# Weights laid out in blocks, w_in cast into the ring and used from there, nine key slots, convolutions first, in a hybrid decoder layer on eight cores

**Trace summary.** How to read it: one execution, slowest core, us unless ns; L and a number is a source line. 1 busy time by engine, 2 the same in 40 slices (tenths; PEclk the granted TensorE clock), 3 DMA queues, 4 the chain that set the end, 5 groups by cost and what they waited for, 6 DMA issues and landing times.

```text
span 2971.7 us, 46224 instructions; the slowest of 8 cores (2952.1 to 2971.7 us)
## 1 busy us (share of the span) xinstructions
PE 2243.5 (75%) x14451; PEld 1377.7 (46%) x14573; DVE 1880.9 (63%) x3147; ACT 1524.7 (51%) x2707; POOL 1144.0 (38%) x916
## 2 busy tenths in 40 slices
PE   1454788888787888766869797988788887883967
PEld 0342546464544535324447464646363644531525
DVE  1138175878789899894003648497979899899000
ACT  3233555555555555534555555555565555543541
POOL 1024344444363514422325353535252442512533
PEclk9875898989898988987979898989989898896988
DMA  9899956555445535332456565545453544431346
GB/s 290 271 275 176 214 178 202 175 195 174 163 151 177 167 110 187 126 107 79 144 168 203 188 206 178 198 172 192 169 185 128 188 138 140 160 107 64 135 149 206
DMA packets 159632, 507.58 MB, mean 171 GB/s; under 512 B 15521, under 2 KB 45217, under 8 KB 156322
## 3 DMA queue, kind: packets, MB, share of 16 engines
q1 hardware_dynamic: 148354, 489.42, 49.5%
q0 software_dynamic: 11040, 15.21, 3.3%
HBM read 480.45 MB, written 42.99 MB: 176 GB/s over the span
## 4 chain that ended last, share of the span: by engine, by line
PE 43%; DVE 23%; ACT 11%; issue 8%; DMA 6%; POOL 5%; SPq 2%; DVEq 0%; ACTq 0%; POOLq 0%
DVE arena L1271 15%; PE be L828 9%; PE be L815 7%; PE be L550 6%; DVE arena L1238 4%; DMA arena<-x 3%; PE be L793 3%; PE al L651 3%; PE be L613 2%; DMA arena<-wblk 2%; PE al L667 2%; PE al L648 2%; PE be L734 2%; DVE arena L1278 1%; POOL arena L1447 1%
## 5 line engine op out<-in xcount | busy, mean ns | idle before, releaser
L1271 DVE TENSOR_SCALAR_CACHE_REDUCE arena<-arena 128x384 int8<-128x384 f32 (+6 forms) x728 | 1045.5, 1473 | 0.8 <-issue 0.8
L1238 DVE SCALAR_TENSOR_TENSOR arena<-arena 128x512 f32<-128x512 f32 (+3 forms) x320 | 348.4, 1097 | 565.1 <-ACT arena L972 542.2
L815 PE MATMUL be<-arena 128*128 128x256 bf16 x4096 | 509.4, 283 | 26.1 <-ACT arena L1128 19.4
L828 PE MATMUL be<-arena 128*128 128x512 bf16 x1993 | 476.9, 384 | 8.5 <-DMA arena<-wblk 4.7
L985 ACT ACTIVATE arena<-al 128x1024 bf16<-128x1024 f32 x272 | 277.8, 1021 | 376.1 <-PE al L651 248.5
L1447 POOL TENSOR_TENSOR arena<-arena 128x512 bf16<-128x512 f32 x256 | 304.4, 1194 | 428.6 <-ACT arena L1128 428.3
L815 PEld LDWEIGHTS be<-arena 128*128 128x128 bf16 x4096 | 405.7, 101 | 114.6 <-issue 50.1
L828 PEld LDWEIGHTS be<-arena 128*128 128x128 bf16 x2048 | 203.0, 99 | 250.3 <-issue 23.8
L550 PE MATMUL be<-arena 128*128 128x256 bf16 x2048 | 267.6, 295 | 16.9 <-DMA arena<-wblk 15.5
L1128 ACT ACTIVATE arena<-be 128x512 f32<-128x512 f32 x256 | 153.0, 598 | 179.1 <-PE be L815 166.4
L550 PEld LDWEIGHTS be<-arena 128*128 128x128 bf16 x2048 | 215.6, 106 | 62.9 <-issue 18.6
(11 more groups left out here) (182 smaller groups left out, 3250.4 us busy)
## 6 DMA issues: line engine op xcount, KB each, us to landing
arena<-wblk SPq DMA_DIRECT2D x752, 512.0 KB, 4.6
arena<-x SPq DMA_DIRECT2D x64, 512.0 KB, 4.7
arena<-w_up SPq DMA_DIRECT2D x16, 1024.0 KB, 11.8
out<-arena SPq DMA_DIRECT2D x32, 512.0 KB, 3.0
...
wblk<-arena SPq DMA_DIRECT2D x16, 512.0 KB, 12.3
wblk<-w_down POOLq DMA_DIRECT2D x16, 512.0 KB, 49.9
...
```

Source lines behind the costliest of these rows:

```text
L815: mm = e.matmul(out=bb(k % 2)[:, f * 256:(f + 1) * 256], lhsT=wv[:, kc, f * 128:(f + 1) * 128], rhs=hnT[:, kc, :], start=(kc == 0), stop=( ...
L828: mm = e.matmul(out=bb(2 * a + nh), lhsT=aT[:, 4 * fg + f4, a * 128:(a + 1) * 128], rhs=w[:, f4, :], start=(fg == 0 and f4 == 0), stop=(fg ...
L1238: e.scalar_tensor_tensor(out=Sc, in0=rr[n % 2][:, half, 0:wd], scalar=wI[p % 2][:, a, h:h + 1], in1=pert[:, c:c + wd] if h == 0 else Sc, o ...
L1271: e.tensor_scalar(out=junk8[:, a, 0:n], in0=S2[:, a, 0:n], scalar1=thr[:, a:a + 1], scalar2=None, op0=ALU.is_ge, op1=ALU.add, accum_out=cn ...
```

**Starting point.**

- median of 3 runs: 2974.5 us (2973.12 to 3102.39)
- profiled execution: 2973.28 us
- its span, slowest core (6): 2971.7 us
- spans of the eight cores: 2952.1 to 2971.7 us
- mean granted clock: 0.874 to 0.880
- PE, DVE, ACT, POOL busy: 75%, 63%, 51%, 38%
- moved by DMA: 507.58 MB, mean 171 GB/s

**Reference program.**

```python
D_MODEL, BATCH, SEQ, TOPK_MAX, CHUNK, CONV_WIDTH = 1024, 16, 2048, 256, 128, 4
u = rms_norm(h, norm_pre_mix)
q, k, v, qi, ki, wi, z, xbc, dt = split(u @ w_in)        # 2636 columns
ki = layer_norm(ki)
score[t, s] = sum_h wi[t, h] * relu(qi[t, h] . ki[s])     # causal
idx = top_k(score, 256)                                   # 256 keys for each query
attn = softmax(q . k[idx] / 8 + rel_bias) @ v[idx]        # 8 heads, 2 kv heads
xbc = silu(conv4(xbc) + conv_b)                           # depthwise, causal
ssd = mamba2_scan(xbc, dt, z)                             # chunks of 128, gated RMSNorm
h = h + rms_norm(concat(attn, ssd) @ w_out, norm_post_mix)
f = square(relu(rms_norm(h, norm_pre_mlp) @ w_up)) @ w_down
out = h + rms_norm(f, norm_post_mlp)
```

**Patch.**

- The host hands all weights over as 47 blocks of 128x2048 fp32, in the order of the blocks in wblk. Loads, stores and casts move whole blocks.
- w_in: SP loads a block, VectorE scales and casts it straight into the ring (one TENSOR_TENSOR with the gains broadcast, in place of ScalarE's casts), TensorE uses it there for pair 0, and SP stores it to wblk for later pairs. There is no meeting of the engines, and x is loaded first. w_up and w_out go through the same kind of multiplication.
- kT, kiT and v1 have nine slots. Only p = 0 is `first`; pair 8 is ordered like any other. The memset of H moves to X 0 on POOL. A score matmul that would run over the end of the slots is cut in two.
- The tail: S 0 to 3, then X 19, A 0 and 1, S 4 and 5, then O 0 to 3 and A 2 to 8, O 4, A 9 to 11, O2. Its norms in O are computed for each half by itself. The copy of Hbf moves from X 8 to X 9.
- The fp32 scratch of the key norm (kiraw, kicen, kirs) shares bytes with yoff_sb and t2_sb, which adds waits on `a_kiT` in X 2 and X 4.

```diff
-    kT = take(BF16, [128, L])
+    kT = take(BF16, [128, L + 256])
...
+    kiraw, kicen, kirs = flat(yoff_sb)[:, 0:256], flat(yoff_sb)[:, 256:512], flat(t2_sb)[:, 0:256]
...
+    def slot(p):
+
+        return (p % NPS + NPS * (p // NPS)) % (NPS + 1)
...
     def first(p):
-        return p < NP and p % NPS == 0
+        return p == 0
...
     def s_mix(po, pa):
         o, a, t = cut("O", po, 5), cut("A", pa, 13), cut("O2", po, 2)
-        return a[0:2] + o[0:4] + a[2:8] + o[4:5] + a[8:11] + t + a[11:13]
+        return o[0:4] + a[2:9] + o[4:5] + a[9:12] + t[0:1] + a[12:13] + t[1:2]
+
+    def s_third(ps, po, pa):
+
+        return (cut("S", ps, 4) + s_X(po, 19, 20) + cut("A", pa, 2) + cut("S", ps, 6)[4:5]
+                + weave(cut("S", ps, 6)[5:6], s_mix(po, pa)))
...
-            order += cut("F", p - 2, 1) + s_X(p - 1, 19, 20)
-            order += weave(cut("S", p, 6), s_mix(p - 1, pa)[0:9]) + s_mix(p - 1, pa)[9:]
+            order += cut("F", p - 2, 1) + s_third(p, p - 1, pa)
...
         def weights():
             n = taken[0]
             taken[0] += 1
-            pe.wait_ge(d_w[n % N_RING], 16 * (n // N_RING + 1))
+            if n < N_IN_BLK:
+                pe.wait_ge(v_in, n + 1)
+            else:
+                pe.wait_ge(d_w[n % N_RING], 16 * ring_loads(n))
...
             elif k == 2:
+                act.wait_ge(a_kiT, keyed_before(p))
                 act.wait_ge(p_yoff, u + 1)
...
+            for n in range(N_IN_BLK):
+                dve.wait_ge(d_in32[n % NIN32], 16 * (n // NIN32 + 1))
+                if n >= N_RING:
+                    dve.wait_ge(blocks[n - N_RING][1], blocks[n - N_RING][2])
+                    dve.wait_ge(d_in16[n % N_RING], in_stores(n))
+                e.tensor_tensor(out=ring[n % N_RING].rearrange("p (a b) -> p a b", a=8),
+                                in0=in_stage[n % NIN32].rearrange("p (a b) -> p a b", a=8),
+                                in1=pp[:, PP_GMIX:PP_GMIX + 8].unsqueeze(2).broadcast_to([128, 8, 256]),
+                                op=ALU.mult).then_inc(v_in, 1)
...
+            e.dma_start(out=wblk[cast[k]], in_=w32_d[cast[k]]).then_inc(d_castO if k < 2 else d_castD, 16)
...
+        def convert_in():
+            for n in range(NIN32):
+                in_load(n)
+            load_x(1)
             for h in range(8):
                 sp.wait_ge(a_Rsb, h + 1)
                 e.dma_start(out=E_d.ap()[h, :].rearrange("(p m) -> p m", p=128), in_=Rsb[h]).then_inc(d_E, 16)
...
+            for n in range(N_IN_BLK):
+                in_store(n)
+                if n + NIN32 < N_IN_BLK:
+                    in_load(n + NIN32)
+                if n == 1:
+                    sp.wait_ge(d_E, 128)
+                    for h in range(8):
+                        for dl in range(2):
+                            src = bass.AP(E_d, h * 128 * 384 + 127 + 128 * dl, [[383, 128], [1, 128]])
+                            e.dma_start(out=Bt32[:, dl, h, :], in_=src).then_inc(d_Bt, 16)
```

More of the change, by code:

```diff
@@ L126, in wait_ge, with _blocks @@
             self.met[sem.num] = v
+def _blocks(w_in, w_out, w_up, w_down):
+    cols = lambda w: w.reshape(8, 128, -1, 256).transpose(2, 1, 0, 3)
+    rows = lambda w: w.reshape(-1, 4, 128, 2, 512).transpose(0, 3, 2, 1, 4)
+    parts = [cols(w_in), rows(w_out), cols(w_up), rows(w_down)]
+    return np.ascontiguousarray(np.concatenate([a.reshape(-1, 128, 2048) for a in parts], 0))
 def weave(a, b):
@@ L156, in build @@
     x_d = dram_in("x", [ntok, D_MODEL])
-    win_d = dram_in("w_in", [D_MODEL, W_IN_COLS])
-    wout_d = dram_in("w_out", [1024, 1024])
-    wup_d = dram_in("w_up", [1024, 4096])
-    wdn_d = dram_in("w_down", [4096, 1024])
+    w32_d = dram_in("w", [N_BLK, 128, 2048])
     consts_d = dram_in("consts", [128, CO_N])
@@ L249, in build @@
     phase_base = cur[0]
+    cur[0] = phase_base
+    kT = take(BF16, [128, L + 256])
+    kiT = take(BF16, [128, L + 256])
+    v1 = take(BF16, [128, nt + 2, 192])
+    xt = take(F32, [128, 1024])
+    xb = take(BF16, [128, 2, 1024])
+    uT = take(BF16, [128, 8, 256])
+    qT = [take(BF16, [128, 4, 256]) for _ in range(2)]
+    qiT = take(BF16, [128, 2, 256])
+    xbcT = take(BF16, [128, 8, 259])
+    sz = [take(F32, [128, 2, 512]) for _ in range(2)]
+    setup_base = cur[0]
     csetup = take(F32, [128, CS_N])
@@ L629, in stage_I @@
             pe.wait_ge(*a_free[bk + 1])
+            s0 = slot(p - p % NPS + c // 256) * 256
+            whole = wd <= 256 or s0 < NPS * 256
             for half in range(2):
-                mm = e.matmul(out=ab(bk + half)[:, 0:wd], lhsT=qiT[half * 64:(half + 1) * 64, hp, a * 128:(a + 1) * 128],
-                              rhs=kiT[half * 64:(half + 1) * 64, c:c + wd], start=True, stop=True)
+                lhsT = qiT[half * 64:(half + 1) * 64, hp, a * 128:(a + 1) * 128]
+                ki = kiT[half * 64:(half + 1) * 64, :]
+                w0 = wd if whole else 256
+                mm = e.matmul(out=ab(bk + half)[:, 0:w0], lhsT=lhsT, rhs=ki[:, s0:s0 + w0], start=True, stop=True)
+                if not whole:
+                    mm = e.matmul(out=ab(bk + half)[:, 256:wd], lhsT=lhsT, rhs=ki[:, 0:wd - 256], start=True, stop=True)
             mm.then_inc(p_idx, 1)
@@ L833, in tensor @@
         setup()
-        meet(1)
         for st, p, k in order:
@@ L858, in scalar @@
         act = Queue(e)
-        def meet(n):
-            e.activation(out=misc[:, 0:1], in_=misc[:, 0:1], func=AF.Copy).then_inc(bar["act"], 1)
-            for x in ("pe", "dve", "pool", "sp"):
-                act.wait_ge(bar[x], n)
         def setup():
@@ L1174, in vector @@
         dve = Queue(e)
[L1176 to L1179 removed]
         def setup():
[L1182 removed]
+            e.memset(small, 0.0)
             dve.wait_ge(d_const, 96)
@@ L1455, in stage_F @@
                 e.tensor_tensor(out=tmp[:, a, :], in0=tmp[:, a, :], in1=h1[:, a, :], op=ALU.add).then_inc(o_out, 1)
-        convert()
-        meet(1)
-        for k in range(NST):
-            pool.wait_ge(d_st16[k], in_stored(8))
         for st, p, k in order:
@@ L1503, in setup, with in_load, in_store @@
             e.dma_start(out=convb32, in_=convb_d).then_inc(d_const, 16)
-            for c in range(NST):
-                in_load(c)
+            load_x(0)
+        def in_load(n):
+            e.dma_start(out=in_stage[n % NIN32], in_=w32_d[n]).then_inc(d_in32[n % NIN32], 16)
+        def in_store(n):
+            sp.wait_ge(v_in, n + 1)
+            e.dma_start(out=wblk[n], in_=ring[n % N_RING]).then_inc(d_in16[n % N_RING], 16)
+        def convert_in():
+            for n in range(NIN32):
+                in_load(n)
+            load_x(1)
             for h in range(8):
@@ L1572, in load_block @@
             else:
-                w_wait()
-            e.dma_start(out=ring[n % N_RING], in_=wblk[blocks[n][0]]).then_inc(d_w[n % N_RING], 16)
+                for s in range(NW16):
+                    sp.wait_ge(d_w16[s], w_stored(NW + (s - NW) % NW16))
+            e.dma_start(out=ring[n % N_RING], in_=wblk[b]).then_inc(d_w[n % N_RING], 16)
         setup()
-        load_x(0)
-        meet(1)
-        sp.wait_ge(d_gp, 48)
+        convert_in()
         taken, loaded, stored_all = 0, 0, False
```

332 lines of the change are left out of this document (131 added, 201 removed).

**Effect.** Change in run time: -2.5%.

The changed kernel takes 2898.5 us (median); the ratio to the kernel before is 0.9753, 95% interval 0.9731 to 0.9775. It is 2.5% faster, some 74 us (0.0247 x 2974), against the 106 that I summed; the predicted time was 2867, the range 2820 to 2910. The time lies in the range, 11.5 us under its upper end and next to rival B's 2902, but the terms don't add up as I wrote them.

A forecast was written before the change was run, and what follows sets the result against it. No engine bounds it all: DMA loads at the start, TensorE with its waits up to pair 5, VectorE in pairs 6 and 7. Gains 35 + 20 + 48 + 3 = 106 us, so 2973.3 - 106 = 2867 us, range 2820 to 2910.

The forecast's parts named there:

- rival B: Start gives back its gain: big casts run ahead of x, landing after some 60 us, not 19.6; 2902 us, chance 0.14.
- Start: From the beginning to the scores of pair 2: fewer loads, x first, faster casts; 35 us earlier, bounds 0 and 55.
- The first two steps: At the start: scores of pair 0 43 us earlier, then scores of pair 1 25 us earlier.
- Tail: New order and half-wise norms at an iteration's end: 2.4 us shorter, counted as 8 x 2.5 = 20 us.
- All four waits: TensorE's waits in the new tail: 2.5 us ahead of X 19, 2.4 of GT, 6 of q, 3.3 of hn transposes.
- Rival C: New tail's waits add instead of covering: 5 us lost in each of 8 pairs; 2937 us, chance 0.12.
- Nine slots: Between the sequences: pair 8 no longer waits for sequence 0's drain; pair 9's scores at 1537, not 1585, 48 us.
- The rest: Remaining edits: 3 us at the last pair, 0 for the copy of Hbf, 0 for the shared scratch.
- The last pair: At the end of the kernel: half-wise norms start O's uncovered chain through POOL 2 to 3 us earlier; 3 us.
- Rival D: Shared scratch makes writes of y_off wait for the next pair's keys, 13 us each; 3049 us, chance 0.04.
- Rival E: More than summed: the tail covers all its waits, 8 us in 8 pairs; 2823 us, chance 0.06.

The follow-up runs named there:

- e5: The change, but the 18 casting DMAs read w_out and w_down in their old row layout; ratio 0.9623 to the kernel before, 39 us faster than the change.
- e12: The change with the old list order at the end of an iteration and the norms of O for both halves together; ratio 0.9686 to the kernel before.
- e6: The change, but the norms of O take one Ln and one Exp for both halves together; ratio 0.9692 to the kernel before, 18 us faster than the change.
- e4: The change, but the end of an iteration in the old list order, the split of S kept; ratio 0.9812 to the kernel before, 18 us slower than the change.
- e3: The change, but pair 8 again starts as a first pair; ratio 0.9874 to the kernel before, 36 us slower than the change.
- e7: The change, but the copy of H to Hbf stands at its old, earlier step; ratio 0.9842 to the kernel before, 26 us slower than the change.
- e10: The kernel before, with only the copy of H to Hbf moved behind the copy of the SSD output; ratio 0.9914, 26 us faster than before.

**Why the prediction was right or wrong.**

**Start, 35: wrong, nothing at pair 2.** The first two steps held: pair 1's scores 24 us earlier (203.55 to 179.21) against 25. At pair 0, 43 were counted and 52 came on TensorE (127.99 to 75.75), but only 31 reached pair 0's mask, since VectorE waited for a block of w. The step that failed is "Rows of 64 KB in place of 2 KB should come near that: 10 us less in which x (19.6 us to land then) and the ring wait". I counted the casts' own time, and even that fell by 2 us and not by 10. Their packets became 32 times larger, and the load beside them got its turn only between two of them: x landed in 66.2 us, not 19.6. That is rival B as written, place, cause and size (40 us, 39 measured by e5), and I gave it 0.14. The Trainium skill ("DMA: Bandwidth & Descriptors", Queues, rings and completion order) has each engine alternate between its queues at the grain of a packet; the trace agrees, with 352 packets of one queue to 352 of the other while x waits, and so does e5, 18.5 us against 66.2 at equal bytes. I cited the rule and still left my sum on the other side, although it spoke of the very packets that the diff enlarges.

**Tail, 20: near in length, wrong in its parts.** All four waits were met within 1 us, and the tail of iteration 3 was 56.4 us for 57.4. Over ten tails the mean fell by 1.8 us (60.8 to 59.0) for the 2.4 that were recorded. But the term put two choices into one sum, and one of them loses. The order shortens a tail by 1.7 to 2.0 us (e12 to e6, e4 to the change). The halves lengthen it by 2.5 to 2.8 (e6 to the change, e12 to e4), and in time they cost 18 us with the new order. The step that failed is "half by half, with a second Ln and Exp, in about 6": the 0.9 us over today's 5.1 was seen, but set against the gain of the order and never by itself, and at O 4 it comes once more. What makes up for it is the rest of the diff, most likely the split of S, which the prediction doesn't name: with neither the order nor the halves, e12's tail is 2.6 us shorter than the old one. Rival C didn't come, as the tail isn't longer than before. Whether the tail gave its 20 us in time can't be told (see the sum), and where the order's own gain goes between e12 and e6, which take the same time, was not found.

**Nine slots, 48: right in mechanism, 36 measured.** Pair 9's scores came at 1536.80 for 1537, TensorE no longer waited for the bisection of pair 7, and VectorE's idle time fell into two pieces, though around the masks of pair 8 and not ahead of its scores. The term was a quarter too high as e3 measures it.

**The rest, 3: wrong by its parts.** The last pair: from its mask to the end of the span it is 2971.7 - 2748.4 = 223.3 us before and 2896.2 - 2674.7 = 221.5 after on the slowest cores, 1.8 us less for the 3 predicted, and 223.3 again with whole norms (e6). The same halves cost 18 us in the other pairs. "The copy of Hbf moves one step later: 0, ScalarE is 51% busy" is another step that failed: 26 us, by e7 and e10. A busy share says nothing of an engine that executes in order; the question was what the copy waited for and what stood behind it. Rival D didn't come: no wait for the keys ahead of y_off is in ScalarE's waits. Rival E's time did not come either.

**The sum.** That the total fell into the range is in part luck. The start gave nothing of its 35 us at pair 2, the nine slots 12 less than counted, and a copy that stood at nothing gave 26. These two measured gains, 36 + 26 = 62 us, leave about 12 of the 74, give or take 15, for the start, the tail as a whole and the last pair, which the prediction put at 58. Within that remainder order and halves cost 20 us by e12, so the other edits of the diff must have given about 30. The shorter tails of e12 against e10 are of that size (2.4 us in 13 tails are 31), but in time only part of it can be placed: between pairs 9 and 15 e12 takes 1024 us (1629 to 2653) and e10 1036 (1670 to 2706). The split of S, the shared scratch and the new slots differ there, and none has a run of its own. This stays open. So does how much of the start is still in the total once later pairs are bound by VectorE.
